# 32 dense tokens in place of 16 get their U activations by fetched rows, and ScalarE makes every third quad's high planes

## The edit

- EXTRA goes from 16 to 32: U matmuls and GELUs of dense tokens have 352 columns, the fetched tokens' picks and those of the 32 tokens together are 160 dot products in a layer in place of 144. The 32 tokens lie in 4 groups of 32 picks.
- With 32 x 32 blocks VectorE's transpose puts the gates where they belong, so the 8 small DMAs that gathered them are gone, and the rounding comes sooner (6 and 8 tiles after the last extra dot in place of 26 and 28).
- The rows of U are spread at 4/3 a U tile in place of 23/18. In the U stage 102 of the fetched tokens' 128 dots are made (113 before), the other 26 (15 before) beside the V tiles, one in 3.5 tiles in place of one in 6. The conditioning dots of layer 0 in the V stage stand at every 8th and then every 4th tile in place of every 6th.
- For every third quad ScalarE makes the high planes as well (four activations more), and VectorE leaves them out.
- `gate_hi`, `z_extra` and `gate_extra` lie elsewhere in memory.

```diff
-EXTRA = 16
+EXTRA = 32
 DENSE_U = DENSE_T - EXTRA
 GROUPS_OF_PICKS = P // EXTRA
+def high_by_act(q):
+    return q % 3 == 2
...
-    return range(min(U_SUMS, 23 * (n - ROWS_FROM) // 18), min(U_SUMS, 23 * (n - ROWS_FROM + 1) // 18))
+    return range(min(U_SUMS, 4 * (n - ROWS_FROM) // 3), min(U_SUMS, 4 * (n - ROWS_FROM + 1) // 3))
...
-EXTRA_GEL, EXTRA_TURN, EXTRA_LOAD, EXTRA_HI, EXTRA_LO = (EXTRA_DONE + n for n in (2, 4, 13, 26, 28))
+EXTRA_GEL, EXTRA_TURN, EXTRA_HI, EXTRA_LO = (EXTRA_DONE + n for n in (2, 4, 6, 8))
...
-V_DOT_EVERY = 6
+def dot_tile(i):
+    return 2 + 7 * i // 2
...
+def mod_dot_tile(i):
+    return 2 + 8 * i if i < 12 else 98 + 4 * (i - 12)
...
-        def gather_extra(layer, q):
-            if q == 0:
-                sp_.wait_ge(S("extra_by_dve"), counted(layer)["extra_by_dve"] + GATES_TURNED)
-            at = 2 * EXTRA * (q // 2)
-            sp_.dma_start(gate_extra[picks_of(q), :], turned_extra[at:at + EXTRA, picks_of(q % 2)]
-                          ).then_inc(S("extra_moved"), 16)
...
                 act.wait_ge(S("hot"), past["hot"] + q + 1)
-                for u in range(QUAD):
-                    last = act.activation(plane[:, q % 2, u, 1, :], hot[:, q % 2, 1, u, :].bitcast(F32), ACT.Copy,
-                                          scale=gate_lo[:, QUAD * q + u:QUAD * q + u + 1])
+                for n, part in enumerate((gate_hi.bitcast(F32), gate_lo)):
+                    if n or high_by_act(q):
+                        for u in range(QUAD):
+                            last = act.activation(plane[:, q % 2, u, n, :], hot[:, q % 2, 1, u, :].bitcast(F32),
+                                                  ACT.Copy, scale=part[:, QUAD * q + u:QUAD * q + u + 1])
                 last.then_inc(S("one_lo"), 1)
...
-                pe.wait_ge(S("one"), past["one"] + q + 1)
+                if not high_by_act(q):
+                    pe.wait_ge(S("one"), past["one"] + sum(not high_by_act(i) for i in range(q + 1)))
                 pe.wait_ge(S("one_lo"), past["one_lo"] + q + 1)
...
                                   ALU.is_equal).then_inc(S("hot"), 1)
+                if high_by_act(q):
+                    return
                 dve.wait_ge(S("hot"), past["hot"] + q + 1)
...
-                    dve.transpose(turned_extra[:], z_extra[:]).then_inc(S("extra_by_dve"), 1)
+                    dve.transpose(gate_extra[:], z_extra[:]).then_inc(S("extra_by_dve"), 1)
```

More of the change, by code:

```diff
@@ L107 @@
 EXTRA_COPIED = 16 * (GROUPS_OF_PICKS - 1)
-EXTRA_OUT = EXTRA_COPIED + 16 * GROUPS_OF_PICKS
 H_ROWS_COPIED, GELU_TAKEN, GATES_ROUNDED = 1, 2, 3
@@ L111 @@
 assert quad_step(EXTRA_QUAD - 2) > DC * EXTRA_LO
-V_DOT_EVERY = 6
+def dot_tile(i):
+    return 2 + 7 * i // 2
 def dot_beside(v):
-    i, r = divmod(v - 2, V_DOT_EVERY)
-    return U_DOTS + i if r == 0 and 0 <= i < PICKS - U_DOTS else None
-Z_AT = V_DOT_EVERY * (PICKS - U_DOTS - 1) + 4
+    beside = [U_DOTS + i for i in range(PICKS - U_DOTS) if dot_tile(i) == v]
+    return beside[0] if beside else None
+def mod_dot_tile(i):
+    return 2 + 8 * i if i < 12 else 98 + 4 * (i - 12)
+Z_AT = dot_tile(PICKS - U_DOTS - 1) + 2
 assert Z_AT < Z_HALF
@@ L165 @@
 COUNTS = {"scores": N_WQ, "sc": N_WQ, "ranked": N_WQ, "gate_arg": 1, "gate_exp": 1, "ex": 3, "ex_tp": 3,
-          "exT": 5, "hot": QUADS, "one": QUADS, "one_lo": QUADS, "gate_lo": 1, "g_mm": PAIRS_OF_TOKENS, "g_hi": PAIRS_OF_TOKENS, "g_out": PAIRS_OF_TOKENS, "stored0": 16 * PIECES * ((STORED + 1) // 2), "stored1": 16 * PIECES * (STORED // 2), "picked": 3,
-          "h_rows": 2, "u_row": 16 * U_SUMS // U_ROWS, "extra_in": EXTRA_IN, "extra_moved": EXTRA_OUT, "extra_by_act": 3, "extra_by_dve": 2, "v_row": 16 * PICKS // V_ROWS, "dotted": U_SUMS, "z_gel": 2,
+          "exT": 5, "hot": QUADS, "one": QUADS - QUADS // 3, "one_lo": QUADS, "gate_lo": 1, "g_mm": PAIRS_OF_TOKENS, "g_hi": PAIRS_OF_TOKENS, "g_out": PAIRS_OF_TOKENS, "stored0": 16 * PIECES * ((STORED + 1) // 2), "stored1": 16 * PIECES * (STORED // 2), "picked": 3,
+          "h_rows": 2, "u_row": 16 * U_SUMS // U_ROWS, "extra_in": EXTRA_IN, "extra_moved": EXTRA_COPIED, "extra_by_act": 3, "extra_by_dve": 2, "v_row": 16 * PICKS // V_ROWS, "dotted": U_SUMS, "z_gel": 2,
           "added": PICKS, "acc": DENSE_C - 1, "y_rows": 2 * DENSE_C, "turned": DC,
@@ L275, in build @@
     rowsel = sb("rowsel", [LOW_ROW + HEADS, HEADS, P], F32R)
+    iota_at = place[0]
     iota = sb("iota", [P, P])
@@ L417, in build @@
     hot = sb("hot", [P, 2, 2, QUAD, NKEYS], F32R)
-    gate_hi = hot[:, 0, 0].rearrange("p t e -> p (t e)")[:, 0:DENSE_T]
     place[0] = max(place[0], ranked_end)
@@ L427, in build @@
     share_extra = sb("share_extra", [P, EXTRA])
-    z_extra = sb("z_extra", [P, 2 * EXTRA])
-    gate_extra = z_extra[:, 0:EXTRA]
-    turned_extra = sb("turned_extra", [P, 2 * EXTRA])
     u_end = place[0]
+    place[0] = rowsel_at
+    gate_hi = sb("gate_hi", [P, DENSE_T], F32R)[:]
+    z_extra = sb("z_extra", [P, EXTRA])
+    gate_extra = sb("gate_extra", [P, EXTRA])
+    assert place[0] <= iota_at
     place[0] = share_at
@@ L653, in _ @@
                 load_after(done_to + q - 1)
[L654 to L659, removed]
+            loads(done_to + GROUPS_OF_PICKS - 1, DENSE[layer] + FIRST_UNIT_AT + UNIT_LEAD)
             for s in range(2):
@@ L1148, in peer @@
                     act.wait_ge(S("dotted"), past["dotted"] + EXTRA_FROM + EXTRA)
-                    act.activation(z_extra[:, 0:EXTRA], z_extra[:, 0:EXTRA], ACT.Gelu).then_inc(S("extra_by_act"), 1)
+                    act.activation(z_extra[:], z_extra[:], ACT.Gelu).then_inc(S("extra_by_act"), 1)
                 if n == EXTRA_HI:
-                    act.wait_ge(S("extra_moved"), past["extra_moved"] + EXTRA_OUT)
-                    act.activation(gate_extra_hi[:], gate_extra, ACT.Copy).then_inc(S("extra_by_act"), 1)
+                    act.wait_ge(S("extra_by_dve"), past["extra_by_dve"] + GATES_TURNED)
+                    act.activation(gate_hi[:, DENSE_U:], gate_extra[:], ACT.Copy)
+                    act.activation(gate_extra_hi[:], gate_extra[:], ACT.Copy).then_inc(S("extra_by_act"), 1)
                 for i in range(PIECES):
@@ L1179, in peer @@
                     a_high(n)
-                if layer == 0 and v % 6 == 0 and v // 6 < V_DOTS:
-                    v_ada_load(v // 6)
+                if layer == 0:
+                    for i in range(V_DOTS):
+                        if mod_dot_tile(i) == v + 2:
+                            v_ada_load(i)
             def summed(c):
@@ L2251, in peer @@
             extra_ex = [ex[:, n, DENSE_C - 1].rearrange("p h k -> p (h k)") for n in range(2)]
-            dve.memset(z_extra[:, EXTRA:], 0.0)
             link(dve.scalar_tensor_tensor(out=z[:], in0=extra_ex[0], scalar=float(NKEYS), in1=extra_ex[1],
@@ L2361, in peer @@
                     dve.wait_ge(S("extra_by_act"), past["extra_by_act"] + GELU_TAKEN)
-                    link(dve.tensor_tensor(z_extra[:, 0:EXTRA], z_extra[:, 0:EXTRA], share_extra[:], ALU.mult))
-                    dve.transpose(turned_extra[:], z_extra[:]).then_inc(S("extra_by_dve"), 1)
+                    link(dve.tensor_tensor(z_extra[:], z_extra[:], share_extra[:], ALU.mult))
+                    dve.transpose(gate_extra[:], z_extra[:]).then_inc(S("extra_by_dve"), 1)
                 if n == EXTRA_LO:
@@ L2366, in peer @@
                     dve.tensor_copy(high_part[:, DENSE_U:], gate_extra_hi[:].bitcast(F32))
-                    dve.tensor_tensor(gate_lo[:, DENSE_U:], gate_extra, gate_extra_hi[:].bitcast(F32), ALU.subtract
+                    dve.tensor_tensor(gate_lo[:, DENSE_U:], gate_extra[:], gate_extra_hi[:].bitcast(F32), ALU.subtract
                                       ).then_inc(S("extra_by_dve"), 1)
@@ L2381, in peer @@
                     a_low(v + V_AHEAD)
-                if layer == 0 and v % 6 == 2 and v // 6 < V_DOTS:
-                    v_mod_dot(v // 6)
+                if layer == 0:
+                    for i in range(V_DOTS):
+                        if mod_dot_tile(i) == v:
+                            v_mod_dot(i)
             def summed(c):
```

## The program it belongs to

```python
expert = e1 * PEER_NKEYS + e2                       # 128 picks a token
gate = softmax(top_v)
act = gelu(einsum("td,thkd->thk", xt, expert_u[et])) * gt
y = einsum("thk,thkd->td", act, expert_v[et])
```

## The kernel as it stood

| | |
|---|---|
| median of 3 runs | 3006.51 us (3005.93 to 3009.19) |
| profiled execution, its own time | 3001.15 us |
| its span | 2999.4 us |
| TensorE (PE) busy | 2950.9 us, 98% |
| weight loads (PEld) busy | 2622.0 us, 87% |
| VectorE (DVE) busy | 2589.6 us, 86% |
| ScalarE (ACT) busy | 1523.0 us, 51% |
| GpSimd (POOL) busy | 1668.9 us, 56% |
| HBM traffic over the span | 283 GB/s |
| layer 0: U tiles, V tiles | about 386 to 950 us (with the end of the query tiles ahead of it), about 950 to 1480 us |

### Its profile

One profiled execution on the slowest core, in us unless ns is written; L12 is line 12 of the kernel. 1 busy time (PEld: TensorE's weight loads), 2 busy tenths in 40 slices (PEclk: granted clock), 3 DMA queues, 4 the chain that ended last, 5 costly groups with the idle time before them and its releaser, 6 DMA issues.

```text
span 2999.4 us, 45245 instructions
## 1 busy us (share of the span) xinstructions
PE 2950.9 (98%) x15512; PEld 2622.0 (87%) x15512; DVE 2589.6 (86%) x5084; ACT 1523.0 (51%) x2841; POOL 1668.9 (56%) x1006
## 2 busy tenths in 40 slices
PE   6999999999999999999999999999999999999999
PEld 4888899999999888888787788999999998888887
DVE  7987998898988999998775949998998889988887
ACT  4345335776775333343464743347767763333332
POOL 3434358798876455453255634577888875522221
PEclk9999999999999999999999999999999999999999
DMA  6732246999999999999565522359999999999996
GB/s 260 249 113 98 92 155 213 357 334 386 370 356 389 396 392 392 390 386 378 208 219 160 116 68 85 136 201 331 352 367 378 366 377 386 391 376 371 344 354 228
DMA packets 327201, 863.94 MB, mean 288 GB/s; under 512 B 30480, under 2 KB 151328, under 8 KB 326992
## 3 DMA queue, kind: packets, MB, share of 16 engines
q1 hardware_dynamic: 191936, 438.81, 41.1%
q0 software_dynamic: 78608, 285.58, 25.4%
q10 hardware_dynamic: 56448, 136.86, 12.2%
HBM read 752.69 MB, written 94.90 MB: 283 GB/s over the span
## 4 chain that ended last, share of the span: by engine, by line
PE 74%; DVE 19%; ACT 3%; DMA 2%; issue 1%; POOL 1%; ACTq 0%; DVEq 0%; SPq 0%
PE banks L1344 22%; PE gbank L1344 11%; PE banks L1324 8%; PE banks L1325 8%; PE banks L1326 8%; PE banks L1304 3%; PE banks L1306 3%; PE banks L1305 3%; PE gbank L1681 2%; DVE pick L2233 2%; DMA raw<-stream_dram 1%; DVE pick L2228 1%; DVE i L2182 1%; DVE i L2179 1%; DVE sc L2180 1%
## 5 line engine op out<-in xcount | busy, mean ns | idle before, releaser
L720 POOL TENSOR_TENSOR w_lo<-raw,w_hi 128x1024 fp32r<-128x1024 f32 x351 | 900.8, 2570 | 492.8 <-ACT w_hi L823 489.2
L823 ACT ACTIVATE w_hi<-raw 128x1024 fp32r<-128x1024 f32 x613 | 646.5, 1055 | 577.8 <-PE banks L1344 312.7
L750 POOL DMA_INDIRECT v_rows<-v_dram,row_of x256 | 381.8, 1491 | 584.3 <-DVE fetched L2319 570.6
L1324 PE MATMUL banks<-h_hi,w_hi 128*128 128x368 f32 x2048 | 674.9, 330 | 0.0
L1326 PE MATMUL banks<-h_hi,w_lo 128*128 128x368 f32 x2048 | 672.9, 329 | 0.0
L1325 PE MATMUL banks<-h_lo,w_hi 128*128 128x368 f32 x2048 | 672.8, 329 | 0.0
L1324 PEld LDWEIGHTS banks<-h_hi,w_hi 128*128 128x128 f32 x2048 | 384.4, 188 | 1.4 <-POOL w_lo L720 1.1
L1325 PEld LDWEIGHTS banks<-h_lo,w_hi 128*128 128x128 f32 x2048 | 384.3, 188 | 0.0
L1326 PEld LDWEIGHTS banks<-h_hi,w_lo 128*128 128x128 f32 x2048 | 384.1, 188 | 0.0
L742 POOL DMA_INDIRECT u_rows<-u_dram,row_of x256 | 257.0, 1004 | 160.7 <-DVE z L2305 124.7
L2319 DVE SCALAR_TENSOR_TENSOR fetched<-v_rows,share,fetched 128x1024 f32<-128x1024 f32 x254 | 326.8, 1287 | 1.7 <-DMA v_rows<-v_dram,row_of 1.3
(11 more groups left out here) (394 smaller groups left out, 5112.1 us busy)
## 6 DMA issues: line engine op xcount, KB each, us to landing
raw<-stream_dram SPq DMA_DIRECT2D x613, 512.0 KB, 5.7
gel_dram<-gel ACTq DMA_DIRECT2D x248, 192.0 KB, 5.5
gin<-gel_dram SPq DMA_DIRECT2D x62, 768.0 KB, 10.7
g_dram<-stage ACTq DMA_DIRECT2D x56, 768.0 KB, 11.1
gates<-g_dram SPq DMA_DIRECT2D x64, 672.0 KB, 7.6
ada_w<-ada_dram ACTq DMA_DIRECT2D x36, 512.0 KB, 7.5
ada_mid<-ada_dram ACTq DMA_DIRECT2D x24, 512.0 KB, 5.3
ada_first<-ada_dram SPq DMA_DIRECT2D x8, 1024.0 KB, 17.6
```

Of the source, the lines that this page charges most:

```text
L720: pool.tensor_tensor(w_lo[:, s, :], raw[:, s, :], w_hi[:, s, :].bitcast(F32), ALU.subtract).then_inc(split_lo, 1)
L750: pool.indirect_dma_start(v_rows[:, j % V_ROWS, :], None, (v0, v1)[layer], bass.IndirectOffsetOnAxis(ap=row_of[:, j:j + 1], axis=0)).then_ ...
L823: act.activation(w_hi[:, s, :], raw[:, s, :], ACT.Copy).then_inc(split_hi, 1)
L1324: pe.matmul(out, wh, h_hi[:, k, 0:DENSE_U], start=(k == 0), stop=False)
```

## Forecast, written ahead of the run

TensorE's gapless matmuls were taken to bound the U stage, with the ranking limiting its first tiles: 32 us saved over two layers, less 6 us for everything against it, gives 26 us and 2981 us, between 2972 and 2992.

## On the chip

Change in run time: +1.1%.

The changed kernel took 3038.2 us (median of 4 runs, 3033.26 to 3040.8); the kernel before took 3006.22 us beside it. The ratio is 1.0107, with a 95% interval from 1.0095 to 1.012: 32 us slower, where 25 us faster had been forecast.

The account below looks back on a forecast made before the run.

Parts of the forecast that it names:

- the term for everything that stands against the 32 us of gain: U and V stages: VectorE's excess, ScalarE's longer burst and denser memory traffic together, 3 us a layer taken off.
- the 32 us of gain: U stage: matmuls 6.7 ns shorter, counted over 100 tiles x 24 after the ranking, 16 us a layer.
- ScalarE's doubled burst: U stage: ScalarE's planes take 1.3 us more at a time and may hold up a gate matmul at times.
- VectorE's excess beside the extra rows: U stage, 24 tiles: some 4.45 us of work for a tile of about 4.3 us, an excess of 3 us, partly waited for.
- the denser traffic: U and V stages: memory traffic gets denser; no size of its own, within the 3 us a layer.
- VectorE got 22 us less work a layer: U stage: 32 high planes a layer at 0.69 us go to ScalarE, taking 22 us off VectorE.
- The case to the other side that was thought strongest: Extra stretch and V of layer 0: VectorE and GpSimd fall behind, DMA holds V, some 20 us a layer, 3015 us; slower 0.05.
- The end of the ranking bounds the first 26 U tiles: U stage: no slack before the ranking's end, so 28 tiles gain nothing, 4.5 us a layer lost.
- The 11 ordinary dots that moved to the V stage: V stage: 11 ordinary dots of a layer move there, which has room; no cost was counted.
- the 16 us that were worked out: U stage after the ranking: 100 tiles x 24 matmuls x 6.7 ns saved, 16 us a layer.

Follow-up runs that it names:

- the kernel with both edits: The changed kernel with all high planes made by VectorE again and the extra dots reading one operand in PSUM (wrong values, same work): 2999.57 us, ratio 0.9974.

## Review

### Why the prediction was wrong

The forecast was 2981 us, 25 us faster; the kernel took 3038.2 us, 32 us slower.

**The main cause: ScalarE makes the high planes too late.** In every third group of four tokens (a quad) the change gives ScalarE eight planes in place of four. ScalarE works in order: it comes to the planes of a quad only after the GELU of the running U tile, which itself waits for TensorE. In the kernel before, its four low planes ended at 510.91 us in one such place, and the gate matmul that needs them started at 511.01. With eight planes (2.5 us in place of 1.3) the matmul waited 1.26 us there, and in the whole run TensorE waited 27.3 us in 36 waits for these planes. Put alone into the kernel before, with the 16 extra tokens as they were, this part made it 38 us slower (3044.9 against 3007.4 us). Taken out of the changed kernel alone, it gave back 16 us; taken out where the extra dots were also made fast, 29 us (3028.6 to 2999.6 us). It isn't the whole: with it alone taken out the kernel took 3021.7 us, still 14 us more than before. Two further parts, below, gave back 10 to 22 and 27 us. Among these sizes the order isn't clear-cut; ScalarE's planes are called the main cause because they alone, put into the kernel before, cost more than the whole change did.

**The step that failed** was the term for everything that stands against the 32 us of gain. The prediction named ScalarE's doubled burst, VectorE's excess beside the extra rows and the denser traffic, and took off 3 us a layer for all of it. For ScalarE the mechanism was named ("may hold one up at times"), but none of its rows says how much time lay between the end of the planes and the matmul: 0.1 us in the place above. That VectorE got 22 us less work a layer was no help there, since at those places the gate matmuls waited for ScalarE. The losses came to about 64 us in both layers (3038.2 us against 3006.2 - 32), in place of 6. The case to the other side that was thought strongest, VectorE and GpSimd falling behind with the fetched rows, held a part of the truth, but it left ScalarE out and with 3015 us it too came out too fast.

**The second cause, also mis-sized: the extra dots are slow because of GpSimd.** A dot of an extra row multiplies the row by a copy of the token's activations in SBUF. These dots were taken at 1.63 us, the mean of the 16 of before. The 32 of layer 0 took 1.86 us, the 32 of layer 1 1.76 us, single ones 4 us, and one of those made TensorE wait 2.8 us. A dot with both operands in SBUF that is held by GpSimd's subtraction (2.4 us) ends 1.1 us after the end of the latter. GpSimd is held too: its fetch issues beside these dots took 1.68 us (median), 0.955 us where the dots had one operand in PSUM, and TensorE waited 10.9 us for its subtractions, 15.0 us with ScalarE's planes taken out, and 3.5 us once the dots were fast as well. While the extra rows of layer 0 were dotted (602 to 722 us, 24 tiles) VectorE was busy 4.56 us a tile, near the 4.45 us that had been worked out. But a tile took 4.99 us on average, where one without a wait takes 4.32: 16 us lost in one layer's stretch, by both causes, where an excess of 3 us had been seen and a part of it priced. With the fetched tokens' activations in PSUM in place of the SBUF copy (wrong values, the same work) every dot took 1.2 us, and the time fell by 10 us with ScalarE's planes as changed, and by 22 us with them back on VectorE (3021.7 to 2999.6 us). The Trainium skill, page "SBUF — State Buffer", section "Who interferes with whom", says that a VectorE instruction with two SBUF inputs contends with a GpSimd instruction that reads SBUF, and that one with at most one SBUF input outside the two-port modes doesn't. The traces agree: 4.05 and 2.29 us beside the subtraction, 1.206 to 1.225 us for all 320 dots with one operand in PSUM.

**What remains is the work of the rows itself.** With both causes gone the kernel took 2999.6 us, 8 us under before and not the 32 us of the narrower matmuls. With the fetches and dots of the extra tokens left out as well it took 2972.3 us. With rows of half the length it took 2992.8 us. So in the tiles of 352 columns the fetches and dots of 32 tokens cost 27 us of the 32 us that the narrower matmuls save, while those of 16 tokens in the tiles of 368 columns had hidden behind TensorE, which waited almost nowhere. A few microseconds of it may go with the bytes. Of the rest the traces show that TensorE waited 8.2 us for VectorE, which was late for gate matmuls, and 3.5 us for GpSimd's subtraction; without the rows neither is listed in the U stages. How all of it divides among VectorE's time, GpSimd's and the clock stays open.

**What was right.** The matmul of 352 columns starts every 0.160 us in place of 0.167. The end of the ranking bounds the first 26 U tiles: TensorE came to the transposes 3.4 us early and waited 1.08 us for it. The bound isn't quite fixed, since the ranking ended 1.4 us sooner (489.66 against 491.10 us), and why wasn't tested. The 11 ordinary dots that moved to the V stage cost nothing in layer 1 (522.3 us before, 522.1 after). Without the rows the two U stages are 18 and 17 us shorter, against the 16 us that were worked out.

**What had been left out.** V of layer 0 got 5 us longer in the changed kernel (523.8 to 528.8), where the prediction's sum has nothing for it; it was 2.5 to 5 us longer in all variants with 352 columns, and it wasn't tested why.

### What to carry to other kernels

Before work is moved to an engine with idle time, look for the smallest distance between the end of what it makes and the start of what needs it, at every place of a pattern that drifts, not at its busy share: ScalarE was busy for half of the span, and four activations more in every third group cost 38 us. Price a kind of instruction by what runs beside it and not by its mean, and count that here waits put into a tightly paced stage were paid in full and more, while the gain of the narrower matmuls was paid out in full only where no other engine came late.

### What the runs showed of the hardware that was not expected

A dot with both operands in SBUF can lose to a GpSimd subtraction that starts later. The dot that started at 641.41 us was held until 645.46 us by a subtraction that started at 641.99; at 641.03 GpSimd had begun to issue a fetch. Another one did the same at 703.41 (3.95 us). But a dot that started at 602.34 us took 1.23 us, though a subtraction began at 603.28. The kernel before with ScalarE's planes alone has eight more such pairs: where the subtraction started 0.35 to 0.47 us after the dot, the dot was held (four times, 3.87 to 3.98 us), and where it started 0.67 to 0.86 us after it, it wasn't (four times, 1.22 us). With the three above, every dot was held up to 0.58 us and none from 0.67 us on. The Trainium skill, page "SBUF — State Buffer", section "Who interferes with whom", says that issue order decides who blocks. The six held dots don't fit that if the recorded starts are the ones that count; they would if a dot takes its turn only some 0.6 us after its recorded start, which no run here tests.

A fetch under way doesn't hold such a dot by itself: one that started at 625.02 us, 0.14 us after an issue had begun, took 1.22 us.

A wait of TensorE can cost more than its length, though it doesn't always. In the kernel with both edits TensorE stood still before the gate matmul at 750.29 us for 1.88 us. After it the matmuls of 352 columns started 0.29 us apart in place of 0.16 for 3 us, and the granted clock of the stretch was 0.74 (the view of windows; columns: us, PE, PEld, DVE, ACT and POOL busy with counts, clock, DMA share, GB/s):

```profile
740.00:748.00 8.00, 7.63 (x50) 7.37 (x49) 5.92 (x10) 3.72 (x9) 4.94 (x4) 1.00 1.02 416
748.00:754.00 6.00, 4.12 (x18) 3.86 (x17) 5.93 (x11) 3.25 (x8) 5.65 (x5) 0.74 1.03 417
754.00:762.00 8.00, 8.00 (x53) 8.00 (x52) 7.93 (x14) 6.17 (x15) 5.12 (x4) 0.98 1.00 383
```

That is the lower of the clock's two levels, 1.2 GHz, for part of the stretch. It cost some 1.3 us besides the wait (10 distances between matmuls at 0.13 us more). After the longest wait in the U stages of the changed kernel, the 2.80 us before 645.95 us, the clock granted from 645 to 655 us was 1.00.
